# Start addresses of TensorE's operands, and where the last activation of the last expert is transposed

## The chip, the cores and the metric

The kernel runs on one core of a Trainium2 chip. The metric is the time of one launch on the device, in microseconds. Engines: TensorE (PE in the profile, its weight loads PEld), VectorE (DVE), ScalarE (ACT), GpSimd (POOL), and SyncE (SP), which here only issues DMAs. On-chip memory has 128 partitions; byte addresses below are those within a partition.

## The reference

Two layers of an encoder on 256 tokens of width 1024, in float32: a mixer (convolution, differential attention, gated linear attention side by side), then a feed-forward part, then a gated per-layer embedding. In layer 0 the feed-forward part is dense SwiGLU; in layer 1 it is a mixture of eight experts, two for each token. The part that matters here:

```python
def swiglu(h, w_gu, w_down):
    g, u = jnp.split(h @ w_gu, 2, axis=-1)
    return (jax.nn.silu(g) * u) @ w_down
...
    def expert_block(args):
        xb, e = args
        return swiglu(xb, w_gu[e], w_down[e])       # w_gu 1024 x 7168, w_down 3584 x 1024
    ys = lax.map(expert_block, (xs, block_e)).reshape(m_rows, d)
    out = jnp.zeros((t, d), jnp.float32).at[row_tok].add(ys.astype(jnp.float32) * row_w[:, None])
```

## The kernel before

**Products.** Every large product is done in three float32r matmuls (`products`, lines 309 to 313): high part of x by high part of w (L311), high by low (L312), low by high (L313). The activations are the stationary operand (128 columns, 512 bytes), the weights the moving one (up to 512 columns, 2048 bytes).

**The stream of weights.** 411 tiles of 1 MB (128 partitions x 2048 floats) are numbered through the kernel. SyncE loads tile c into `raw[c % 6]` once VectorE has read tile c - 6 (`load_tile`). ScalarE copies it to `w_hi[c % 3]` as float32r once TensorE has used tile c - 3 (`split_hi`, L296). VectorE subtracts, giving `w_lo[c % 3]` (`split_lo`, L302). TensorE waits for that (`tile`) and signals `tile_used`. Each engine runs its own list, in order, and they meet only in semaphores.

**The experts.** Each of 8 experts has 7 blocks of 512 hidden columns. A block is `gate_up` (four tiles, 48 matmuls: gate into bank 0, up into bank 1), `down` of the block before (two tiles, 24 matmuls into banks 4 and 5), and `act_T` (four transposes of the block's activation into bank 2). In between, ScalarE takes the silu of the gate (`gate_of`), VectorE multiplies (`mult`, L1261, signals m_act), and after the transposes ScalarE copies the high part to `ff_hi` (`upper_T`, L751) and VectorE the low part to `ff_lo` (`lower_T`, L1265, signals m_lo). The first block of an expert also scatters the rows of the expert before (L1714, L1716, stationary `pickT`), the sixth gathers the rows of the next (L1700).

**The end.** The last expert's last block has no gate_up beside it. In order: `gate_up`, `down(T_MOE + 8, g, g)`, `act_T(g + 1)`, then `last_down`, which reads the activation just transposed. It does column half s = 0 of both tiles first and signals m_half, so that ScalarE can copy that half out (`expert_out_hi(0)`); then s = 1. After it come `last_scatter`, the norm and the per-layer gate. On ScalarE the split of the gate's first tile (T_MOE + 0) stands ahead of `upper_T(g_end)`, on VectorE that tile's `split_lo` ahead of `lower_T(g_end)`.

**Addresses.** Arrays are laid out in the order in which they are declared, each at the next multiple of 32 bytes; `raw`, the first, starts at byte 16512, which is 128 modulo 512. `xb_lo` is in two pieces that lie inside `z`, and its two halves are used for k = 0 to 3 and 4 to 7. The narrow tiles (272 columns, block b = 3 of `in_proj`, two in each layer) lie in w_hi and w_lo with 1088 bytes from one `kk` to the next; each kk has six matmuls (two row tiles by three products).

Of the kernel before, what the change touches and what calls it, by code (L numbers as in the profile page):

```python
# [18 lines left out]
P = 128  # L19
F32 = mybir.dt.float32  # L20
F32R = mybir.dt.float32r
I32 = mybir.dt.int32
ALU = mybir.AluOpType
ACT = mybir.ActivationFunctionType
# [54 lines left out]


K_ID, K_IOTA, K_RANK, K_REV, K_ONES, K_MEAN = (P * i for i in range(6))
K_MASK = 6 * P
# [34 lines left out]
def build(nc, x, p, norm_mix_g, w_in, conv_w, conv_b, conv_ln_g, conv_ln_b, diff_lambda, diff_subln_g,  # L117
          gla_w_gate2, gla_b_gate, gla_norm_g, w_out, norm_ffn_g, ffn_w_gu, ffn_w_down, router_w,
          moe_w_gu, moe_w_down, ple_w_up, ple_w_gate, ple_norm_g, final_norm_g, consts, out):
    with ExitStack() as ctx:  # L120
        def sb(name, shape, dt=F32):
            return ctx.enter_context(nc.sbuf_tensor(name, [P] + shape, dt))
# [3 lines left out]


        raw = sb("raw", [RING, TILE])
        w_hi = sb("w_hi", [SPLIT, TILE], F32R)
        w_lo = sb("w_lo", [SPLIT, TILE], F32R)  # L130
        cst = sb("cst", [K_END])
        h = sb("h", [TT, D])

        with nc.sbuf_tensor("xb_hi", [P, KC, SEQ], F32R) as xb_hi:
            pass
        xn = sb("xn", [TT, D])
        x_hi = sb("x_hi", [KC, SEQ], F32R)
        x_lo = sb("x_lo", [KC, SEQ], F32R)
        with (nc.sbuf_tensor("z_front", [P, C_DV], F32), nc.sbuf_tensor("xb_lo0", [P, 4, SEQ], F32R) as xb_lo0,
              nc.sbuf_tensor("z_mid", [P, D_IN - 4 * SEQ], F32), nc.sbuf_tensor("xb_lo1", [P, 4, SEQ], F32R) as xb_lo1):  # L140
            pass
        z = sb("z", [TT, D_IN])
        uT = sb("uT", [2, TAPS - 1 + SEQ])
        yc = sb("yc", [2, SEQ])
# [19 lines left out]
        pt = sb("pt", [DEPTH, TT, PLE])  # L164
        p_hi = sb("p_hi", [2, SEQ], F32R)
        p_lo = sb("p_lo", [2, SEQ], F32R)
        ff_hi = sb("ff_hi", [512], F32R)
        ff_lo = sb("ff_lo", [512], F32R)
        zeros = sb("zeros", [512], F32R)
        rw = sb("rw", [KC, N_EXP])  # L170
# [7 lines left out]
        again_t = sb("again_t", [1], I32)  # L178
        pickT = sb("pickT", [SEQ], F32R)

# [16 lines left out]
        xe_hi, xe_lo = (a[:, 0:4, :].rearrange("p k (m n) -> p (k m) n", m=2) for a in (x_hi, x_lo))  # L197
        y_hi, y_lo = (a[:, 4:8, :].rearrange("p k n -> p (k n)") for a in (x_hi, x_lo))
        ps = ctx.enter_context(nc.psum_tensor("ps", [P, 8, 512], F32))

# [274 lines left out]
        def _(act):  # L475
# [272 lines left out]

            def upper_T(m):
                act.wait_ge(m_T, m)  # L750
                nc.scalar.activation(ff_hi[:, :], ps[:, 2, :], ACT.Copy).then_inc(m_hi, 1)  # L751

# [20 lines left out]
            def gather_block(n, g, more):  # L773
# [9 lines left out]
                if more:  # L783
                    expert_rows_hi(n + 1)
                split_hi(act, T_MOE + 11, g)

# [19 lines left out]
            split_hi(act, T_MOE + 0, g_end)  # L806
            upper_T(g_end)
            act.wait_ge(m_half, 1)
# [24 lines left out]
        def _(dve):  # L833
# [428 lines left out]

            def lower_T(m):
                dve.wait_ge(m_hi, m)
                nc.vector.tensor_tensor(ff_lo[:, :], ps[:, 2, :], ff_hi[:, :].bitcast(F32),  # L1265
                                        ALU.subtract).then_inc(m_lo, 1)
# [22 lines left out]
            def gather_block(n, g, more):  # L1289

                split_lo(dve, T_MOE + 6, g)
                lower_T(g + 1)
                if more:
                    dve.wait_ge(m_pickT, n + 1)
                    picks(n + 1)
                for c in range(7, 11):
                    split_lo(dve, T_MOE + c, g)
                mult(g + 2, T_MOE + 7, g)
                if more:
                    expert_rows_lo(n + 1)  # L1300
                split_lo(dve, T_MOE + 11, g)

# [18 lines left out]
            split_lo(dve, T_MOE + 0, g_end)  # L1321
            lower_T(g_end)
            expert_out_lo(again * N_EXP + N_EXP)
# [24 lines left out]
        def _(pe):  # L1348
# [405 lines left out]

            def down(c, r, m, start=False, stop=False):
                pe.wait_ge(m_lo, m + 2)
                for half in range(2):
                    wh, wl = tile(c + half, r)
                    wh, wl = (w.rearrange("p (k m n) -> p k m n", k=2, m=2) for w in (wh, wl))
                    for kk in range(2):  # L1760
                        k = 2 * half + kk
                        for s in range(2):
                            ins = products(ps[:, 4 + s, :], ff_hi[:, k * P:(k + 1) * P], ff_lo[:, k * P:(k + 1) * P],
                                           wh[:, kk, s, :], wl[:, kk, s, :], start and k == 0, stop and k == 3)
                    ins.then_inc(tile_used, 1)

            def last_down(c, r, m):

                pe.wait_ge(m_lo, m + 2)
                tiles = [[w.rearrange("p (k m n) -> p k m n", k=2, m=2) for w in tile(c + half, r)] for half in range(2)]  # L1770
                for s in range(2):
                    for half in range(2):
                        wh, wl = tiles[half]
                        for kk in range(2):
                            k = 2 * half + kk
                            ins = products(ps[:, 4 + s, :], ff_hi[:, k * P:(k + 1) * P], ff_lo[:, k * P:(k + 1) * P],
                                           wh[:, kk, s, :], wl[:, kk, s, :], False, k == 3)
                        if s:
                            ins.then_inc(tile_used, 1)
                    if s == 0:  # L1780
                        ins.then_inc(m_half, 1)

# [40 lines left out]
            gate_up(T_MOE + 4, g, g + 1)  # L1823
            down(T_MOE + 8, g, g)
            act_T(g + 1)
            g = g0 + (N_MB - 1)
# [29 lines left out]
```

## Time and profile before

| | |
|---|---|
| Median of 3 runs | 1544.15 us (1540.29 to 1545.76) |
| The profiled execution, its time | 1544.53 us |
| its span, first to last instruction | 1542.7 us |
| TensorE busy | 1498.7 us (97%), 6889 matmuls |
| VectorE, ScalarE busy | 1207.4 us (78%), 1008.4 us (65%) |
| DMA | 434.29 MB, 282 GB/s over the span |
| Matmuls of 128x512 with ff_hi stationary (L311) | 536, mean 399 ns |

Matmuls are pipelined, so that the durations of successive ones overlap; the pace is the distance of their starts. The chain of work that ended last is followed back from the last instruction. In the tables by line, `ps<-w_hi,x_hi` is a matmul with w_hi moving and x_hi stationary. TensorE's clock is granted in full (2.4 GHz) or at half (1.2 GHz) here.

### The profile page before, as it was taken

How to read it: one execution, taken by the hardware profiler on the slowest of the kernel's cores; microseconds unless marked ns; L12 is line 12 of the kernel's file. 1: busy time of each engine (PE TensorE's matmuls, PEld its weight loads, DVE VectorE, ACT ScalarE, POOL GpSimd, SP SyncE). 2: the span in 40 equal slices, each digit the busy share in tenths (PEclk: the TensorE clock that was granted, in tenths of full speed). 3: DMA queues.
4: the chain of work that ended last, by engine and by line, in shares of the span. 5: the costliest groups of instructions: out<-in, count | busy, mean ns of one | idle time of the engine just before them, and what ended most of it. 6: DMA issues, size and time to landing. Idle time of an engine off the chain costs nothing.

```text
span 1542.7 us, 19669 instructions
## 1 busy us (share of the span) xinstructions
PE 1498.7 (97%) x6889; PEld 1227.3 (80%) x6889; DVE 1207.4 (78%) x983; ACT 1008.4 (65%) x917; POOL 13.3 (1%) x25
## 2 busy tenths in 40 slices
PE   7989999999989999999999999999999999999986
PEld 6877888877877788888888888888888888888865
DVE  5876444456877888988888898898898888888874
ACT  5656344366756777777667767777677767777754
POOL 3000000000000000000000000000000000000000
PEclk9989999999989999999999999999999999999998
DMA  9614665545424999999999999999999999999950
GB/s 335 201 55 152 202 190 177 188 154 164 163 80 146 332 373 351 349 358 361 333 354 371 337 344 370 332 350 373 339 353 359 363 338 352 366 341 351 361 215 28
DMA packets 198648, 434.29 MB, mean 282 GB/s; under 512 B 7571, under 2 KB 32345, under 8 KB 198617
## 3 DMA queue, kind: packets, MB, share of 16 engines
q1 hardware_dynamic: 197224, 431.13, 79.1%
q0 software_dynamic: 1248, 2.69, 0.5%
q8 instruction: 19, 0.31, 0.1%
q10 hardware_dynamic: 144, 0.07, 0.0%
q14 instruction: 13, 0.10, 0.0%
HBM read 432.80 MB, written 1.05 MB: 281 GB/s over the span
## 4 chain that ended last, share of the span: by engine, by line
PE 95%; DVE 2%; ACT 2%; issue 1%; DMA 0%; SPq 0%; DVEq 0%; ACTq 0%
PE ps L311 29%; PE ps L312 29%; PE ps L313 29%; PE ps L1350 3%; PE ps L1700 2%; PE ps L1481 1%; PE ps L1714 0%; PE ps L1716 0%; ACT w_hi L296 0%; PE ps L1486 0%; DMA h<-x_d 0%; DVE w_lo L302 0%; ACT xb_hi L501 0%; DVE z L971 0%; DVE x_lo L983 0%
## 5 line engine op out<-in xcount | busy, mean ns | idle before, releaser
L302 DVE TENSOR_TENSOR w_lo<-raw,w_hi 128x2048 fp32r<-128x2048 f32 (+1 forms) x411 | 935.8, 2281 | 224.8 <-ACT w_hi L296 223.8
L296 ACT ACTIVATE w_hi<-raw 128x2048 fp32r<-128x2048 f32 (+1 forms) x411 | 783.7, 1909 | 315.5 <-PE ps L313 313.6
L311 PE MATMUL ps<-w_hi,x_hi 128*128 128x512 f32 (+1 forms) x1184 | 472.7, 399 | 10.0 <-DVE w_lo L302 3.4
L312 PE MATMUL ps<-w_lo,x_hi 128*128 128x512 f32 (+1 forms) x1184 | 464.3, 392 | 0.0
L313 PE MATMUL ps<-w_hi,x_lo 128*128 128x512 f32 (+1 forms) x1184 | 463.7, 392 | 0.0
L311 PEld LDWEIGHTS ps<-w_hi,x_hi 128*128 128x128 f32 x1184 | 225.3, 190 | 57.4 <-issue 6.8
L313 PEld LDWEIGHTS ps<-w_hi,x_lo 128*128 128x128 f32 x1184 | 224.9, 190 | 49.0
L312 PEld LDWEIGHTS ps<-w_lo,x_hi 128*128 128x128 f32 x1184 | 225.4, 190 | 44.9
L311 PE MATMUL ps<-w_hi,ff_hi 128*128 128x512 f32 x536 | 214.0, 399 | 6.1 <-DVE ff_lo L1265 4.7
L312 PE MATMUL ps<-w_lo,ff_hi 128*128 128x512 f32 x536 | 213.3, 398 | 0.0
L313 PE MATMUL ps<-w_hi,ff_lo 128*128 128x512 f32 x536 | 213.1, 398 | 0.0
L311 PEld LDWEIGHTS ps<-w_hi,ff_hi 128*128 128x128 f32 x536 | 101.5, 189 | 30.7 <-DVE w_lo L302 4.9
L313 PEld LDWEIGHTS ps<-w_hi,ff_lo 128*128 128x128 f32 x536 | 101.4, 189 | 24.7
L312 PEld LDWEIGHTS ps<-w_lo,ff_hi 128*128 128x128 f32 x536 | 101.5, 189 | 24.1
L311 PE MATMUL ps<-w_hi,xb_hi 128*128 128x512 f32 x208 | 82.8, 398 | 0.0
L312 PE MATMUL ps<-w_lo,xb_hi 128*128 128x512 f32 x208 | 81.3, 391 | 0.0
L313 PE MATMUL ps<-w_hi,xb_lo 128*128 128x512 f32 x208 | 81.3, 391 | 0.0
L747 ACT ACTIVATE z<-ps 128x512 f32<-128x512 f32 x56 | 33.6, 599 | 45.2 <-PE ps L313 45.1
L1350 PE MATMUL ps<-cst,z 128*128 128x128 f32 x356 | 52.3, 273 | 3.2 <-DVE z L971 1.4
L1350 PEld LDWEIGHTS ps<-cst,z 128*128 128x128 f32 x356 | 42.9, 140 | 15.2 <-DVE z L971 2.7
L866 DVE SCALAR_TENSOR_TENSOR yc<-uT,vcol,yc 128x256 f32<-128x256 f32 x120 | 49.7, 479 | 0.1
L313 PEld LDWEIGHTS ps<-w_hi,xb_lo 128*128 128x128 f32 x208 | 39.0, 188 | 9.0
(236 smaller groups left out, 821.8 us busy)
## 6 DMA issues: line engine op xcount, KB each, us to landing
raw<-moe_w_gu_d SPq DMA_DIRECT2D x224, 1024.0 KB, 5.3
raw<-moe_w_down_d SPq DMA_DIRECT2D x112, 1024.0 KB, 5.4
raw<-ffn_w_gu_d SPq DMA_DIRECT2D x44, 512.0 KB, 4.6
raw<-w_in_d SPq DMA_DIRECT2D x20, 1024.0 KB, 6.0
raw<-ffn_w_down_d SPq DMA_DIRECT2D x10, 1024.0 KB, 4.9
raw<-w_out_d SPq DMA_DIRECT2D x8, 1024.0 KB, 5.1
raw<-ple_w_gate_d SPq DMA_DIRECT2D x8, 1024.0 KB, 5.3
raw<-w_in_d SPq DMA_DIRECT2D x4, 544.0 KB, 9.4
```

The lines of the kernel that those rows point to most:

```text
L296: nc.scalar.activation(w_hi[:, c % SPLIT, 0:w], raw[:, c % RING, 0:w], ACT.Copy).then_inc(hi_ready, 1)
L302: nc.vector.tensor_tensor(w_lo[:, c % SPLIT, 0:w], raw[:, c % RING, 0:w], w_hi[:, c % SPLIT, 0:w].bitcast(F32), ALU.subtract).then_inc(lo_ ...
L311: nc.tensor.matmul(acc, xh, wh, start=start, stop=False)
L312: nc.tensor.matmul(acc, xh, wl, start=False, stop=False)
L313: return nc.tensor.matmul(acc, xl, wh, start=False, stop=stop)
L747: nc.scalar.activation(silu_g[:, :], ps[:, 0, :], ACT.Silu).then_inc(m_silu, 1)
L866: ins = nc.vector.scalar_tensor_tensor(out=yc[:, j, :], in0=src, scalar=w, in1=yc[:, j, :], op0=ALU.mult, op1=ALU.add)
L1350: return nc.tensor.transpose(dst, src, ident[0:n, 0:n])
L1481: nc.tensor.matmul(score(t, c, i), qT[c * DH:(c + 1) * DH, i, t * P:(t + 1) * P], kT[c * DH:(c + 1) * DH, i, 0:n], start=i % per_bank == 0 ...
L1700: ins = nc.tensor.matmul(ps[:, 6 + k // 4, (k % 4) * P:(k % 4 + 1) * P], xn[:, t, k * P:(k + 1) * P], pick[:, t, :], start=t == 0, stop=t ...
```

## The change

It has two parts. First, the arrays that TensorE reads in products are declared in another order and padded, so that each starts at a multiple of 512 bytes:

| array | start modulo 512 before | after |
|---|---|---|
| raw, w_hi, w_lo, cst | 128 | 0 |
| x_hi, x_lo, xn, xb_hi, xb_lo (k 0 to 3), z | 64 | 0 |
| xb_lo (k 4 to 7) | 128 | 0 |
| ff_hi, ff_lo, p_hi, p_lo, zeros, pickT | 480 | 0 |
| h | 64 | 448 |

A row of z has 11328 bytes, so its second row, with ff and pick, starts at 64 more in both (128 before, 64 after).

Second, in the last expert `act_T(g + 1)` moves from behind `down` to between its two tiles; the high and low parts go to `end_hi` and `end_lo`, which are p_hi and p_lo. On VectorE `mult` moves ahead of the split of tile 10 and `lower_T` ahead of the split of tile 11; on ScalarE `upper_T` goes ahead of the split of tile 11. `last_down` does the first tile whole and then the second, and signals m_half after the last product of s = 0, six matmuls before its end.

```diff
+LINE = 128
+TO_LINE = 96
+Z_PAD = -(C_DV + 4 * SEQ + D_IN - 4 * SEQ) % LINE
+Z_END = -(TT * D_IN) % LINE
...
+        sb("to_line", [TO_LINE])
         raw = sb("raw", [RING, TILE])
         w_hi = sb("w_hi", [SPLIT, TILE], F32R)
         w_lo = sb("w_lo", [SPLIT, TILE], F32R)
-        cst = sb("cst", [K_END])
-        h = sb("h", [TT, D])
...
         x_lo = sb("x_lo", [KC, SEQ], F32R)
+        ff_hi = sb("ff_hi", [512], F32R)
+        ff_lo = sb("ff_lo", [512], F32R)
+        p_hi = sb("p_hi", [2, SEQ], F32R)
+        p_lo = sb("p_lo", [2, SEQ], F32R)
+        zeros = sb("zeros", [512], F32R)
...
-              nc.sbuf_tensor("z_mid", [P, D_IN - 4 * SEQ], F32), nc.sbuf_tensor("xb_lo1", [P, 4, SEQ], F32R) as xb_lo1):
+              nc.sbuf_tensor("z_mid", [P, D_IN - 4 * SEQ + Z_PAD], F32), nc.sbuf_tensor("xb_lo1", [P, 4, SEQ], F32R) as xb_lo1):
             pass
         z = sb("z", [TT, D_IN])
+        sb("z_end", [Z_END])
+        pickT = sb("pickT", [SEQ], F32R)
+        cst = sb("cst", [K_END])
+        h = sb("h", [TT, D])
...
+        end_hi, end_lo = (a[:, :, :].rearrange("p j n -> p (j n)") for a in (p_hi, p_lo))
...
@@ ScalarE
-            def upper_T(m):
+            def upper_T(m, hi=ff_hi):
                 act.wait_ge(m_T, m)
-                nc.scalar.activation(ff_hi[:, :], ps[:, 2, :], ACT.Copy).then_inc(m_hi, 1)
+                nc.scalar.activation(hi[:, :], ps[:, 2, :], ACT.Copy).then_inc(m_hi, 1)
...
                 if more:
                     expert_rows_hi(n + 1)
+                else:
+                    upper_T(g + 2, end_hi)
                 split_hi(act, T_MOE + 11, g)
...
             split_hi(act, T_MOE + 0, g_end)
-            upper_T(g_end)
             act.wait_ge(m_half, 1)
...
@@ VectorE
-                for c in range(7, 11):
+                for c in range(7, 10):
                     split_lo(dve, T_MOE + c, g)
-                mult(g + 2, T_MOE + 7, g)
                 if more:
+                    split_lo(dve, T_MOE + 10, g)
+                    mult(g + 2, T_MOE + 7, g)
                     expert_rows_lo(n + 1)
+                else:
+                    mult(g + 2, T_MOE + 7, g)
+                    split_lo(dve, T_MOE + 10, g)
+                    lower_T(g + 2, end_hi, end_lo)
                 split_lo(dve, T_MOE + 11, g)
...
             split_lo(dve, T_MOE + 0, g_end)
-            lower_T(g_end)
...
@@ TensorE
-            def down(c, r, m, start=False, stop=False):
+            def down(c, r, m, start=False, stop=False, between=None):
...
                     ins.then_inc(tile_used, 1)
+                    if between and half == 0:
+                        between()
...
             def last_down(c, r, m):
 
                 pe.wait_ge(m_lo, m + 2)
...
+                for half in range(2):
+                    wh, wl = tile(c + half, r)
+                    wh, wl = (w.rearrange("p (k m n) -> p k m n", k=2, m=2) for w in (wh, wl))
+                    for s, kk in ((0, 0), (0, 1), (1, 0), (1, 1)):
+                        k = 2 * half + kk
+                        ins = products(ps[:, 4 + s, :], end_hi[:, k * P:(k + 1) * P], end_lo[:, k * P:(k + 1) * P],
+                                       wh[:, kk, s, :], wl[:, kk, s, :], False, k == 3)
+                        if (s, k) == (0, 3):
+                            ins.then_inc(m_half, 1)
+                    ins.then_inc(tile_used, 1)
...
             gate_up(T_MOE + 4, g, g + 1)
-            down(T_MOE + 8, g, g)
-            act_T(g + 1)
+            down(T_MOE + 8, g, g, between=lambda: act_T(g + 1))
```

## Rows read from the trace of the kernel before

**Rows 1.** Page: span, TensorE's busy time, the chain by engine.

```profile
span 1542.7 us, 19669 instructions
PE 1498.7 (97%) x6889; PEld 1227.3 (80%) x6889; DVE 1207.4 (78%) x983; ACT 1008.4 (65%) x917; POOL 13.3 (1%) x25
...
PE 95%; DVE 2%; ACT 2%; issue 1%; DMA 0%; SPq 0%; DVEq 0%; ACTq 0%
```

**Rows 2.** Windows: stretch, length, busy time (count) by engine, clock, DMA, GB/s.

```profile
540.00:550.00 10.00, 10.00 (x47) 8.15 (x46) 9.18 (x6) 6.95 (x6) 0.00 (x0) 1.00 1.04 394
...
494.90:1486.90 992.00, 991.22 (x4539) 813.88 (x4537) 863.59 (x506) 711.20 (x485) 0.00 (x0) 1.00 0.97 351
```

**Rows 3.** Timeline, TensorE, last expert: start, duration, engine, line, operands, count.

```profile
1470.20 0.39 PE L312 MATMUL ps<-w_lo,x_hi 128*128 128x512 f32 x1
...
1480.95 0.39 PE L311 MATMUL ps<-w_hi,ff_hi 128*128 128x512 f32 x1
...
1486.57 0.60 PE L1350 MATMUL ps<-cst,z 128*128 128x128 f32 x4
```

**Rows 4.** Timeline, TensorE, at the half clock: last down and per-layer gate.

```profile
1492.43 0.63 PE L312 MATMUL ps<-w_lo,ff_hi 128*128 128x512 f32 x1
...
1495.84 0.63 PE L311 MATMUL ps<-w_hi,ff_hi 128*128 128x512 f32 x1
...
1508.30 0.63 PE L312 MATMUL ps<-w_lo,x_hi 128*128 128x512 f32 x1
...
1513.42 0.47 PE L312 MATMUL ps<-w_lo,x_hi 128*128 128x512 f32 x1
```

**Rows 5.** Groups by line and shape: count, busy us, mean ns, idle before.

```profile
L311 PE MATMUL ps<-w_hi,x_hi 128*128 128x512 f32 x1152 | 463.6, 402 | 10.0 <-DVE w_lo L302 3.4 <-DVE x_lo L983 3.3 <-DVE x_lo L850 3.2
...
L311 PE MATMUL ps<-w_hi,ff_hi 128*128 128x512 f32 x536 | 214.0, 399 | 6.1 <-DVE ff_lo L1265 4.7 <-DVE ff_lo L1138 1.4
...
L311 PE MATMUL ps<-w_hi,xb_hi 128*128 128x512 f32 x208 | 82.8, 398 | 0.0
...
L311 PE MATMUL ps<-w_hi,x_hi 128*128 128x272 f32 x32 | 9.1, 285 | 0.0
```

**Rows 6.** Timeline, TensorE: the four matmuls with zeros moving.

```profile
145.51 1.09 PE L1640 MATMUL ps<-zeros,x_hi 128*128 128x512 f32 x4
```

**Rows 7.** Timeline, TensorE, narrow tile: first matmuls of kk 0, 2, 3, next tile.

```profile
50.29 0.29 PE L311 MATMUL ps<-w_hi,x_hi 128*128 128x272 f32 x1
...
51.81 0.28 PE L311 MATMUL ps<-w_hi,x_hi 128*128 128x272 f32 x1
...
52.55 0.28 PE L311 MATMUL ps<-w_hi,x_hi 128*128 128x272 f32 x1
...
53.30 0.28 PE L311 MATMUL ps<-w_hi,x_hi 128*128 128x272 f32 x1
```

**Rows 8.** Timeline, VectorE and TensorE, first block of the second expert.

```profile
638.12 6.99 DVE L302 TENSOR_TENSOR w_lo<-raw,w_hi 128x2048 fp32r<-128x2048 f32 x3
...
640.66 0.39 PE L311 MATMUL ps<-w_hi,x_hi 128*128 128x512 f32 x1
```

**Rows 9.** Timeline, ScalarE, around the last activation.

```profile
1486.76 1.91 ACT L296 ACTIVATE w_hi<-raw 128x2048 fp32r<-128x2048 f32 x1 [0.89 <-PE ps L313]
1488.58 0.58 ACT L751 ACTIVATE ff_hi<-ps 128x512 fp32r<-128x512 f32 x1
```

**Rows 10.** Timeline, VectorE, around the last activation.

```profile
1478.09 4.55 DVE L302 TENSOR_TENSOR w_lo<-raw,w_hi 128x2048 fp32r<-128x2048 f32 x2 [0.94 <-ACT w_hi L296]
1483.11 2.29 DVE L302 TENSOR_TENSOR w_lo<-raw,w_hi 128x2048 fp32r<-128x2048 f32 x1 [0.46 <-ACT w_hi L296]
1485.32 0.68 DVE L1261 TENSOR_TENSOR z<-z,ps 128x512 f32<-128x512 f32 x1
...
1490.91 0.68 DVE L1265 TENSOR_TENSOR ff_lo<-ps,ff_hi 128x512 fp32r<-128x512 f32 x1
```

**Rows 11.** Timeline, TensorE: last down's start, last scatter's start.

```profile
1491.84 0.79 PE L311 MATMUL ps<-w_hi,ff_hi 128*128 128x512 f32 x1 [4.68 <-DVE ff_lo L1265]
...
1499.65 0.39 PE L1727 MATMUL ps<-x_hi,pickT 128*128 128x512 f32 x1
```

More of the change, by code:

```diff
@@ L164, in build @@
         pt = sb("pt", [DEPTH, TT, PLE])
[L165 to L169, printed above, removed]
         rw = sb("rw", [KC, N_EXP])
@@ L178, in build @@
         again_t = sb("again_t", [1], I32)
-        pickT = sb("pickT", [SEQ], F32R)
         vrows = kx_half[:, :, :, :].rearrange("p t a n -> p (t a) n")[:, 0:DEPTH, :]
@@ L1261, in mult, with lower_T @@
                 nc.vector.tensor_tensor(ff[:, :], silu_g[:, :], ps[:, 1, :], ALU.mult).then_inc(m_act, 1)
-            def lower_T(m):
+            def lower_T(m, hi=ff_hi, lo=ff_lo):
                 dve.wait_ge(m_hi, m)
-                nc.vector.tensor_tensor(ff_lo[:, :], ps[:, 2, :], ff_hi[:, :].bitcast(F32),
+                nc.vector.tensor_tensor(lo[:, :], ps[:, 2, :], hi[:, :].bitcast(F32),
                                         ALU.subtract).then_inc(m_lo, 1)
@@ L1765, in down @@
                     ins.then_inc(tile_used, 1)
+                    if between and half == 0:
+                        between()
             def last_down(c, r, m):
                 pe.wait_ge(m_lo, m + 2)
[L1770 to L1781, printed above, removed]
+                for half in range(2):
[8 more added lines that the diff above has]
+                    ins.then_inc(tile_used, 1)
             def first_block(n, g):
```

## The prediction

> **What bounds the kernel.** I read the page's busy shares and the chain that ended last first: the reader is to see that TensorE is busy for 1498.7 of 1542.7 us and that 95% of the chain lies on it, on the three matmuls of `products` [rows 1]. Next the page's slices and the windows: in the expert stage (494.9 to 1486.9 us, 64% of the span) TensorE has under 1 us of idle time, its clock is granted in full, and the DMA engines are busy for 97% of the time at 351 GB/s [rows 2]. Only waits on TensorE's path, or the pace of its matmuls, can move the end.
>
> So I took the pace from starts in the timeline, since the durations (0.39 us) overlap. With x_hi/x_lo stationary, 47 steps take 1480.95 - 1470.20 = 10.75 us: 228.7 ns each. With ff_hi/ff_lo stationary, 24 steps take 1486.57 - 1480.95 = 5.62 us: 234.2 ns [rows 3]. Where the clock is at its lower level (1.2 GHz), twelve steps with x stationary take 1513.42 - 1508.30 us, 426.7 ns, and eight with ff stationary take 1495.84 - 1492.43 us, 426 ns [rows 4]: 512 columns at one a cycle, with no surplus and no difference. At 2.4 GHz one a cycle would be 213.3 ns. The surplus of 15.4 ns (x) and 20.9 ns (ff) exists at the full clock only, so it looks like a feed of operands that can't quite keep up, which is what a start address could touch. The steps don't depend on what ScalarE and VectorE do beside them.
>
> **Part 1, the addresses.** Both operands of the products change. Byte starts modulo 512: x_hi, x_lo, xb_hi and half of xb_lo 64 to 0 (the other half 128 to 0); ff, p, zeros and pickT 480 to 0; w_hi and w_lo, the moving ones, 128 to 0. How many matmuls (each row of the group stands for the three lines of `products`): 3 x 1152 + 3 x 32 + 3 x 208 = 4176 with x or xb, 3 x 536 = 1608 with ff [rows 5]; by the code 2 tiles of 24 with p, and 9 times 8 in the scatters with pickT, 120 together.
>
> (a) The 480s. 480 is 32 past a multiple of 64; 64 and 128 are not. The ff pace is 5.5 ns over the x pace with the same moving arrays [rows 3], and four matmuls with x stationary and zeros (480) moving stand (1.09 - 0.39)/3 = 233 ns apart, also slower [rows 6]. It can't be told from this whether the offset or the high place in the partition does it, but the change takes both away. Gain: 1608 x 5.5 = 8.8 us, and 120 x 5.5 = 0.7 us for p and pickT.
>
> (b) From 64 or 128 to 0. No row has TensorE's large operands at 0, so this is bounded. Below: xb_lo's two halves (64 and 128) share one pace, which says nothing changes: 0. Nearest row with a difference: the narrow tiles (272 columns, one `kk` every 1088 bytes, so moving starts are 128, 192, 256, 320 modulo 512). The twelve steps of kk = 0 and 1 take 1.52 us, the six of kk = 2 0.74, the six of kk = 3 0.75 [rows 7]; the second tile repeats it with 1.51, 0.74 and 0.75. The kk at 256, the only multiple of 256, is the shortest both times: 123.3 ns against 4.53 us / 36 = 125.8 ns. That is 2.5 ns a matmul. I take 2.5 for each matmul. If it goes with the bytes streamed, 2048 against 1088, it is 4.7. Upper end: all of the 15.4. A loss isn't excluded either: with both operands at 0 the two reads could collide; against it, half of the xb_lo matmuls already have both at 128 and run at the same pace.
> Sum: 4176 x 2.5 = 10.4, 1608 x 2.5 = 4.0, 120 x 2.5 = 0.3 us. With (a): 24.2 us. TensorE is idle for 44 us in all [rows 1], nearly all outside the expert stage, around the mixers; the 864 x-products outside the experts and the FFN lie partly ahead of such waits, and 864 x 2.5 = 2.2 us is halved: -1.1. Part 1: 23.1 us.
>
> The Trainium skill speaks against part 1. SBUF — State Buffer, Specifications, gives lines of 16 bytes, and 64, 128 and 480 are all multiples of 16; Operand start alignment asks only for a multiple of the element size. By that (a) and (b) are zero, and the ff pace of 234.2 against 228.7 contradicts it unless something else makes it. TensorE: Matmul & The Clock Gate, Back-to-back issue gap, gives N/2.4 + 2.5 = 216 ns for 512 columns; by that some 13 ns of each x matmul are recoverable.
>
> Who must keep up. The tightest tile, once per expert, is the fourth of an expert's first block: the first of three splits in a row is done at 638.12 + 2.29 = 640.41, and TensorE takes it at 640.66 [rows 8]: 0.25 us. From that block's start to this tile lie 36 matmuls, so 2.5 ns each eat 0.09 us; a stall begins at about 7 ns. A plain block has 15.1 us of VectorE work (6 splits of 2.29, and 0.68 and 0.69 for mult and lower_T [rows 8, 10]) against 17 us of TensorE, no bound. Other edits: the transposes' identity and h move too, with 128-column fp32 matmuls; nothing in the rows says that they care. DMA: a plain block wants 6.29 MB in about 17 us, 370 GB/s; the window at 540 us reaches 394 [rows 2]. At 2.5 to 5 ns a matmul the demand grows by 1.5 to 2.5%: below it.
>
> **Part 2, the last activation.** Now: the last whole block's down ends at 1486.57, then four transposes; ScalarE has a split queued ahead of upper_T (1486.76 to 1488.67) and copies until 1489.16; VectorE splits, then does lower_T, 1490.91 to 1491.60; TensorE starts the last down at 1491.84 [rows 3, 9 to 11]. It then runs its first ten matmuls at the lower clock, and ends at 1499.65 [rows 4, 11]: 7.81 us where 24 x 234.2 ns are 5.62.
> After, step by step, on the same clock: mult goes ahead of split 10 on VectorE. Split 9 ends at 1482.64, mult (0.68 us) at 1483.3 [rows 10]. Down's first half ends at 1480.95 + 12 x 0.2342 = 1483.76, so TensorE's new wait (m_act) is met 0.5 us early; what is queued behind it is the second half of down. Transposes 1483.76 to 1484.1; second half to 1486.92. ScalarE: split 10 is done when VectorE begins its own at 1483.11; upper_T now waits until 1484.4 and ends at 1485.0; behind it are queued split 11 (to 1486.9; now it could begin at 1484, so about 1 us later) and the gate tile's. VectorE: split 10 to 1485.40, lower_T to 1486.1, split 11 from 1486.9 to 1489.2. TensorE: last_down starts at 1486.92 with no wait, as lower_T is 0.9 us early; its second half needs split 11 at 1489.73, 0.5 us late for a stall. It ends at 1492.55, against 1499.65: 7.1 us (4.9 of waiting, 2.2 of clock). If a queue ahead is late by over 0.5 us, that much comes back. The own buffers end_hi/end_lo are needed since the second half of down still reads ff_hi; p_hi and p_lo are free by then.
> What follows moves as a whole: m_half now comes 6 matmuls (1.4 us) ahead of the end, not 12, and upper and lower copies of the output take 0.60 + 0.69 = 1.3 us: just hidden, at worst 0.2 us. The wait for the second half of the output stays. Ends: 4.7 (the wait alone) and 7.1; I take 7.1 since without the gap nothing lowers the clock. The gate's first matmuls also run at 1.2 GHz, 13 x 0.2 = 2.6 us [rows 4]; that stretch may come out longer or shorter, plus or minus 1.4 us.
>
> **Sum**: 23.1 + 7.1 = 30.2 us. The profiled execution took 1544.53 us against a median of 1544.15, 0.4 us apart: 1544.5 - 30.2 = 1514.
>
> **Rivals.**
> - Only the 480s matter (xb_lo's halves speak for it): 9.5 + 7.1 = 16.6 us, 1528.
> - The gain goes with bytes: 4080 x 4.7 + 96 x 2.5 = 19.4, 1608 x 10.2 = 16.4, 120 x 10.2 = 1.2, less 2.0, with 7.1: 42.1 us, 1502.
> - The feed keeps up altogether, 213 ns. Then a block of 72 products would take 1.24 us less and want 400 GB/s; the DMA queue becomes the bound at 394: 15.97 us against 16.98, 56 blocks, 56.6 us; outside the experts 1488 x 15.4 and 264 x 20.9 ns, 28 us less 2; with 7.1 it is 90 us, 1454. For it: no surplus at 1.2 GHz. Against it: the narrow tile at 256 still stands 123.3 where its columns want 113.3.
> - Addresses don't matter, something else slows ff (it is written while others read it, say): the tail alone, 1537. Against it: zeros, written once at the start, is slow too [rows 6]. This is what the skill's 16-byte lines (SBUF — State Buffer) would give.
> - Slower: both reads of TensorE start at the same offset and collide, each matmul paying at least what the 480s pay now, 5.5 ns: 4176 x 5.5 = 23.0 us lost, and ff no better than now; with the tail 15.9 us slower, 1560. It turns into a loss from 1.7 ns a matmul on. The xb_lo half at 128 with w_hi at 128 speaks against it.
>
> **How the numbers follow.** Forecast 0.34; 480s only 0.24; with bytes 0.18; full feed 0.08; tail alone 0.07; collision 0.05; the rest (a stall in the tail with nothing from addresses) 0.04. The range reaches from a little below the bytes case, 1492, to between 480s-only and the tail alone, 1534: what is left out is the full feed, the tail alone, the collision. Over 0.3% (4.6 us, about what a measurement of this kernel can tell from no change): faster 0.90, same 0.04, slower 0.06.
>
> **What would show it.** Starts with ff stationary should stand as far apart as with x, both at about 226; 229 means 480s only, 224 bytes, below 220 the feed; the narrow tiles should show no shorter kk. At the end of the last expert no wait of 4.7 us for ff_lo, full clock through last_down, and transposes in the middle of a down. Wrong if the x pace rises, if TensorE begins to wait for w_lo once per expert, or if ScalarE waits for raw.

## The result and the profile after

The changed kernel takes 1518.22 us (median of 4 runs, 1514.46 to 1520.58), the kernel before 1544.09 us beside it (4 runs, 1540.29 to 1545.76). The ratio is 0.9825, with a 95% interval of 0.9808 to 0.9842: 25.9 us less by the medians, where 30.2 were forecast. The profiled execution took 1520.58 us.

The page of the changed kernel: span, busy time, two of the costliest groups (busy us, mean ns, idle before with its releaser).

```profile
span 1518.8 us, 19670 instructions
PE 1480.0 (97%) x6889; PEld 1225.9 (81%) x6889; DVE 1205.2 (79%) x983; ACT 1009.0 (66%) x917; POOL 13.3 (1%) x25
...
PE 94%; DVE 3%; ACT 2%; issue 0%; DMA 0%; SPq 0%; DVEq 0%; ACTq 0%
...
L310 DVE TENSOR_TENSOR w_lo<-raw,w_hi 128x2048 fp32r<-128x2048 f32 (+1 forms) x411 | 933.8, 2280 | 208.5 <-ACT w_hi L304 207.2
L304 ACT ACTIVATE w_hi<-raw 128x2048 fp32r<-128x2048 f32 (+1 forms) x411 | 784.4, 1910 | 300.6 <-PE ps L321 299.2
```

The number of matmuls is that of [rows 1]; TensorE's busy time fell by 18.7 us, and it is still the bound. ScalarE waits for TensorE, not for `raw`. The three lines of `products` are now L319 to L321. The windows, columns as in [rows 2], show the expert stage with the same 4539 matmuls in 977.2 us instead of 992.0, at 356 GB/s instead of 351, and ten microseconds of it at 401 instead of 394: the DMA queue hadn't been at its limit.

```profile
494.40:1471.60 977.20, 976.42 (x4539) 812.80 (x4538) 861.23 (x507) 711.86 (x485) 0.00 (x0) 1.00 0.98 356
540.00:550.00 10.00, 10.00 (x48) 8.29 (x47) 9.02 (x6) 7.62 (x6) 0.00 (x0) 1.00 1.03 401
```

TensorE's timeline in the last expert, which answers to [rows 3] and [rows 11]: second matmul of the last gate_up, first of the down, the transposes, the down again, last_down, last_scatter.

```profile
1455.03 0.39 PE L320 MATMUL ps<-w_lo,x_hi 128*128 128x512 f32 x1
...
1465.71 0.39 PE L319 MATMUL ps<-w_hi,ff_hi 128*128 128x512 f32 x1
...
1468.43 0.60 PE L1363 MATMUL ps<-cst,z 128*128 128x128 f32 x4
1468.79 0.47 PE L319 MATMUL ps<-w_hi,ff_hi 128*128 128x512 f32 x1
...
1471.62 0.39 PE L319 MATMUL ps<-w_hi,p_hi 128*128 128x512 f32 x1
...
1477.06 0.39 PE L1740 MATMUL ps<-x_hi,pickT 128*128 128x512 f32 x1
...
1478.63 0.50 PE L1742 MATMUL ps<-x_lo,pickT 128*128 128x512 f32 x1 [0.16 <-DVE x_lo L1238]
```

With x stationary 47 steps take 10.68 us, 227.2 ns each; with ff 12 steps take 2.72 us, 226.7; the 24 of last_down, from p_hi, 5.44 us, 226.7. The two paces of before (229 and 234) have become one. There is no wait at 1471.62, and last_down runs at the full clock. VectorE and ScalarE at that place, which answers to [rows 9] and [rows 10]:

```profile
1467.35 0.68 DVE L1270 TENSOR_TENSOR z<-z,ps 128x512 f32<-128x512 f32 x1
1467.95 2.28 DVE L310 TENSOR_TENSOR w_lo<-raw,w_hi 128x2048 fp32r<-128x2048 f32 x1
1470.15 0.68 DVE L1274 TENSOR_TENSOR p_lo<-ps,p_hi 128x512 fp32r<-128x512 f32 x1
1471.50 4.56 DVE L310 TENSOR_TENSOR w_lo<-raw,w_hi 128x2048 fp32r<-128x2048 f32 x2 [0.67 <-ACT w_hi L304]
```

```profile
1469.07 0.60 ACT L759 ACTIVATE p_hi<-ps 128x512 fp32r<-128x512 f32 x1 [1.24 <-PE ps L1363]
1469.56 1.91 ACT L304 ACTIVATE w_hi<-raw 128x2048 fp32r<-128x2048 f32 x1
```

`mult` (L1270) is done at 1468.03, 0.4 us before the transposes; `lower_T` (L1274) at 1470.83, 0.8 us before last_down; the last split's w_lo at 1471.50 + 2.28 = 1473.78, 0.56 us before the second half of last_down (1471.62 + 12 x 0.2267 = 1474.34).

The span by stretches, from the starts of TensorE's matmuls (us). "FFN" is from the first matmul with xb_hi stationary to the last one with ff_lo in that layer. "MoE" is from the first matmul of the first expert to the last one with x_hi stationary in the last gate_up, "last expert's end" from there to the first matmul of last_scatter. Kernel names are those of the experiments.

| kernel | to the FFN | FFN | to the MoE | MoE | last expert's end | rest | span |
|---|---|---|---|---|---|---|---|
| before | 133.6 | 192.06 | 169.2 | 985.62 | 19.15 | 43.1 | 1542.7 |
| changed | 135.2 | 189.16 | 170.1 | 970.83 | 11.80 | 41.7 | 1518.8 |
| e1, addresses alone | 130.4 | 189.19 | 168.4 | 970.78 | 19.55 | 41.6 | 1519.9 |
| e2, order alone | 132.8 | 192.02 | 169.2 | 985.64 | 12.14 | 43.1 | 1535.0 |
| e3, all at 128 | 132.2 | 189.15 | 168.5 | 970.94 | 11.80 | 41.8 | 1514.3 |
| e9, three pads | 132.0 | 189.16 | 168.5 | 971.02 | 11.80 | 41.8 | 1514.3 |
| e11, changed again | 132.0 | 189.16 | 168.5 | 970.82 | 11.80 | 41.7 | 1514.0 |

MoE, FFN and the last expert's end repeat to about 0.2 us wherever their addresses and order are the same. The first column doesn't: it has 135.2 and 132.0 for one and the same kernel, and this is TensorE's clock. In the window from 40 to 80 us the changed kernel has 202 matmuls at a mean clock of 0.91 in the one profile and 221 at 1.00 in the other. There the lower clock fell partly on the start, where TensorE waits most of the time: the granted clock is 0.94 from 0 to 15 us and 0.97 from 15 to 40, against 1.00 and 1.00 in the first profile. Changed kernel first, then e11:

```profile
40.00:80.00 40.00, 40.00 (x202) 33.75 (x201) 31.66 (x63) 26.07 (x46) 0.00 (x0) 0.91 0.52 174
```

```profile
40.00:80.00 40.00, 40.00 (x221) 34.12 (x219) 33.30 (x62) 27.11 (x47) 0.00 (x0) 1.00 0.49 167
```

So totals of single executions differ by some 3 us for nothing in the code, and I rest the reasons on stretches and paces.

### The profile page after: what moved, and what is told of

It is laid out like the page before. It is cut to its first block, busy times and chain, and to the rows that moved or that the text cites. A ratio compares the mean times of both kernels' runs of the same rounds, so it can differ in the third digit from the quotient of the medians.

```text
span 1518.8 us, 19670 instructions
## 1 busy us (share of the span) xinstructions
PE 1480.0 (97%) x6889; PEld 1225.9 (81%) x6889; DVE 1205.2 (79%) x983; ACT 1009.0 (66%) x917; POOL 13.3 (1%) x25
## 4 chain that ended last, share of the span: by engine, by line
PE 94%; DVE 3%; ACT 2%; issue 0%; DMA 0%; SPq 0%; DVEq 0%; ACTq 0%
PE ps L319 29%; PE ps L321 29%; PE ps L320 29%; PE ps L1363 3%; PE ps L1713 2%; PE ps L1494 1%; ACT w_hi L304 0%; PE ps L1729 0%; PE ps L1727 0%; DVE w_lo L310 0%; PE ps L1499 0%; DMA h<-x_d 0%; DVE yc L875 0%; DVE x_lo L859 0%; ACT xb_hi L509 0%
## 5 line engine op out<-in xcount | busy, mean ns | idle before, releaser
L319 PE MATMUL ps<-w_hi,x_hi 128*128 128x512 f32 (+1 forms) x1184 | 471.4, 398 | 10.0 <-DVE w_lo L310 3.4
L321 PE MATMUL ps<-w_hi,x_lo 128*128 128x512 f32 (+1 forms) x1184 | 463.5, 391 | 0.0
L319 PEld LDWEIGHTS ps<-w_hi,x_hi 128*128 128x128 f32 x1184 | 226.1, 191 | 56.4 <-issue 7.0
L321 PEld LDWEIGHTS ps<-w_hi,x_lo 128*128 128x128 f32 x1184 | 225.7, 191 | 47.3
L319 PE MATMUL ps<-w_hi,ff_hi 128*128 128x512 f32 x528 | 206.2, 391 | 1.4 <-DVE ff_lo L1147 1.4
L321 PE MATMUL ps<-w_hi,ff_lo 128*128 128x512 f32 x528 | 205.6, 389 | 0.0
L320 PE MATMUL ps<-w_lo,ff_hi 128*128 128x512 f32 x528 | 205.4, 389 | 0.0
L319 PEld LDWEIGHTS ps<-w_hi,ff_hi 128*128 128x128 f32 x528 | 99.1, 188 | 21.9 <-DVE ff_lo L1147 1.7
L321 PEld LDWEIGHTS ps<-w_hi,ff_lo 128*128 128x128 f32 x528 | 99.1, 188 | 20.7
L319 PE MATMUL ps<-w_hi,xb_hi 128*128 128x512 f32 x208 | 82.1, 395 | 0.0
L321 PE MATMUL ps<-w_hi,xb_lo 128*128 128x512 f32 x208 | 81.0, 390 | 0.0
L321 PEld LDWEIGHTS ps<-w_hi,xb_lo 128*128 128x128 f32 x208 | 39.0, 188 | 8.3
```

The source lines that it names most:

```text
L319: nc.tensor.matmul(acc, xh, wh, start=start, stop=False)
L320: nc.tensor.matmul(acc, xh, wl, start=False, stop=False)
L321: return nc.tensor.matmul(acc, xl, wh, start=False, stop=stop)
```

## The experiments

**The two parts by themselves.** Theory: they add up, 14.8 us of MoE from the pace and 7 from the end. Rival: one makes the other possible.

e1 is the changed kernel with the old `last_down`, `act_T(g + 1)` behind `down`, and `upper_T`/`lower_T`/`mult` where they were:

```diff
-            down(T_MOE + 8, g, g, between=lambda: act_T(g + 1))
+            down(T_MOE + 8, g, g)
+            act_T(g + 1)
```

> The new addresses with the order of before. The changed kernel's trace has 226.7 ns between starts with x as with ff stationary. Theory (addresses and order add up): 226.7 ns everywhere; the wait of 4.7 us for ff_lo and the half clock after it stay; some 17 us faster than before, 1527. Rival (part of what is put down to the addresses comes with the order): less than 14 us.

e2 is the reverse: the array order and starts of the kernel before, with the new order of work (some of its lines against the changed kernel).

```diff
-        sb("to_line", [TO_LINE])
...
+        cst = sb("cst", [K_END])
+        h = sb("h", [TT, D])
```

> The old addresses with the new order of the last expert. Theory: the paces stay at 229 (x) and 234 ns (ff), no wait for ff_lo, full clock through the last down; 7.1 us faster, 1537. Rival (the saving needs the faster pace, or comes back later): under 5 us.

e1: 1523.07 us against 1548.06 for before on its chip, ratio 0.9849 (0.9831 to 0.9866). e2: 1537.67, ratio 0.9940 (0.9923 to 0.9956). The table separates the two: e1 takes all of the MoE's 14.8 us and the FFN's 2.9, and nothing of the end, e2 7.0 us of the end and nothing else. (The end of e1 is even 0.4 us longer than before: 13 matmuls of its last_down run at the lower clock, not ten.)

The medians say more than that, and what is over stays open. e1 gained 25.0 us where 17 were expected, e2 10.4 where 7.1 were. e3 below, which differs from the changed kernel by one pad and has its stretches, gained 32.1 against 25.9 for the changed kernel. The seven launches of the kernel before on the chip of e1, e2, e3 and e5 took 1545.73 to 1548.40 us at a mean granted clock of 0.984; those beside the changed kernel took 1540.29 to 1545.76, and the profiled one had 0.986. No profile shows where the slower ones lost their time, so the sizes here are those of the stretches, which don't go by the chip: e2's MoE there is 985.64 us, that of before 985.62.

TensorE's timeline in e1 still has the wait, last_down with ff_hi:

```profile
1464.63 0.60 PE L1357 MATMUL ps<-cst,z 128*128 128x128 f32 x4
...
1469.90 0.79 PE L318 MATMUL ps<-w_hi,ff_hi 128*128 128x512 f32 x1 [4.67 <-DVE ff_lo L1272]
```

and in e2 it has none, though 24 matmuls still take 1491.81 - 1486.18 = 5.63 us, 234.6 ns each:

```profile
1486.18 0.40 PE L312 MATMUL ps<-w_hi,p_hi 128*128 128x512 f32 x1
...
1491.81 0.39 PE L1733 MATMUL ps<-x_hi,pickT 128*128 128x512 f32 x1
```

In the MoE and the end the parts add: 14.8 + 7.0 + 0.35 for the end's own matmuls at the better pace.

**Is it the multiple of 512?** In e3 one pad is left out, and everything moves back by 384 bytes, to 128 modulo 512:

```diff
-        sb("to_line", [TO_LINE])
```

> The changed kernel with the pad ahead of raw left out: every operand of a product starts at 128 modulo 512, moving and stationary alike. Theory A (what counts is that both operands start at the same place modulo 512): 226.7 ns as in the changed kernel, 1518. Theory B (a multiple of 512 itself counts): 229 ns for x as before; ff at 229 as well since it is no longer off 64; about 10 us slower than the changed kernel, 1528. The narrow tiles tell too: the kk with the shortest pace is set by moving start minus stationary start under A.

1515.95 us, ratio 0.9798 (0.9782 to 0.9814); the paces and the stretches are those of the changed kernel. The multiple of 512 isn't needed. That leaves the difference of the two starts, or "a multiple of 64". e7 decides: the pad of 96 floats becomes 104, and everything is at 32 modulo 512, like the 480s no multiple of 64.

```diff
-TO_LINE = 96
+TO_LINE = 104
```

> The changed kernel with every operand of a product 32 bytes on, at 32 modulo 512 and no multiple of 64. Theory (only the difference counts): 226.7 ns throughout, as in the changed kernel. Rival (a start off a multiple of 64 costs, as the prediction had it): 230 ns or more.

1518.83 us, last_down again 24 steps in 5.44 us, MoE 971.01. So 0, 32 and 128 modulo 512 are equally good, as long as the moving and the stationary operand have the same start. (e4, e6, e7, e8 and e10 were launched once each; I read their paces, not their totals.)

```profile
1469.84 0.39 PE L319 MATMUL ps<-w_hi,p_hi 128*128 128x512 f32 x1
...
1475.28 0.39 PE L1740 MATMUL ps<-x_hi,pickT 128*128 128x512 f32 x1
```

**Step (a) of the prediction by itself.** e5 is the kernel before with 32 bytes ahead of p_hi, so that ff, p, zeros and pickT go from 480 to 0 and stay where they are in the partition.

```diff
         pt = sb("pt", [DEPTH, TT, PLE])
+        sb("pad", [8])
         p_hi = sb("p_hi", [2, SEQ], F32R)
```

> The kernel before with one pad of 32 bytes ahead of p_hi: p, ff, zeros and pickT start at 0 modulo 512 and stay in their high place; nothing else moves, order as before. Theory (the offset costs 5.5 ns a matmul, not the place): ff at 229 ns or a little under, x stays at 229, 8 to 9 us faster, 1535. Rival (the high place costs it): ff stays at 234 ns, no change of time.

1541.75 us, ratio 0.9958 (0.9942 to 0.9975). The 229 ns did not come: the mean of some 1500 steps with ff stationary is 232.6 ns, 1.5 under before. In the last down 24 steps take 5.57 us:

```profile
1482.56 0.39 PE L312 MATMUL ps<-w_hi,ff_hi 128*128 128x512 f32 x1
...
1488.13 0.60 PE L1351 MATMUL ps<-cst,z 128*128 128x128 f32 x4
```

In its trace the MoE fell by only 1.5 us (984.10), FFN by 0.4 and the last expert's end by 0.6. The medians are 6.3 us apart, and the interval begins at 3.9; what of this isn't in these 2.5 us is the same open surplus as in e1 and e2. ff at 0 is hardly better than at 480 while w is at 128.

**Which differences are good?** Three kernels give each stationary array its own start, with w at 0, by pads in the new layout (e4 shown; in floats, 4 bytes each).

```diff
+        sb("pad_xn", [32])
...
+        sb("pad_x", [112])
...
+        sb("pad_ff", [48])
...
+        sb("pad_p", [72])
```

> The changed kernel with w_hi and w_lo at 0 and the stationary arrays at several places modulo 512: x at 64, xb at 128, ff at 256, p at 32. Written as moving start less stationary start modulo 512: x 448, xb 384, ff 256, p 480. So far: difference 0 gives 226.7 ns, 64 gives 229.1, 128 gives 232.6, 160 gives 234.1. Theory A1 (what counts is the distance, either way round): x 229, xb 232.6, ff 234 or more, p 227 to 229. Theory A2 (only a moving start behind the stationary one in the line costs): x, xb and p near 227. Theory B (multiples of 512 for the moving operand alone): all at 226.7.

e4: 1542.14 us (before 1544.61 on that chip). x at 64 takes 233.3 ns, xb at 128 232.6, ff at 256 226.7, p at 32 233.0. None of the three theories held: A1 wanted 229 for x, 234 or more for ff and 227 to 229 for p, A2 about 227 for x, xb and p, B 226.7 throughout.

```profile
1475.67 0.39 PE L325 MATMUL ps<-w_lo,x_hi 128*128 128x512 f32 x1
...
1486.63 0.39 PE L324 MATMUL ps<-w_hi,ff_hi 128*128 128x512 f32 x1
...
1492.59 0.39 PE L324 MATMUL ps<-w_hi,p_hi 128*128 128x512 f32 x1
...
1498.18 0.39 PE L1745 MATMUL ps<-x_hi,pickT 128*128 128x512 f32 x1
```

x from 1475.67 to 1486.63: 47 steps of 233.2 ns; p from 1492.59 to 1498.18: 24 of 232.9. The x pace is new: w 128 with x 64 (before) gives 229, w 0 with x 64 gives 233. The sign of the difference counts. Write d = (moving start - stationary start) modulo 256: +64 is 64, -64 is 192.

> The same with x at 192, xb at 320, ff at 384, p at 448, the moving arrays at 0: differences x 320, xb 192, ff 128, p 64. Under the theory that the difference alone sets the pace: ff 232.6 and p 229.1, as measured with these differences at other addresses (moving at 128). Under A1 xb 234 or more and x 234 or more. The narrow tiles were shortest at a difference of 192; if that holds for 512 columns, xb is under 229.

e6: 1536.27 us. x at 192, d = -192 = 64: 229.2 ns, that of before. ff at 384, d = 128: 232.6, that of e5. p at 448, d = -448 = 64: 228.9. So the same d gives the same pace at other addresses, as expected. xb at 320, d = 192: 233.3, where the narrow tiles had led me to expect under 229; that missed. The 24 steps with p:

```profile
1487.03 0.39 PE L324 MATMUL ps<-w_hi,p_hi 128*128 128x512 f32 x1
...
1492.52 0.40 PE L1745 MATMUL ps<-x_hi,pickT 128*128 128x512 f32 x1
```

> The new array order and the new order of the last expert, with pads so that the moving arrays start at 0 modulo 512 and the stationary ones at: x 480, xb 256, ff 32, p 0. Theory (the pace goes by the difference of moving and stationary start modulo 256): xb (difference 256) 226.7 ns, p (0) 226.7, ff (difference 480, that is 224) about 233, as measured with few samples, and x (difference 32, a new point) between 226.7 and 229.1. With three quarters of the products on x and xb, the total lies at 1524 to 1530 us. Rival one (modulo 512): xb at 256 is not as fast as p at 0. Rival two (an offset of 32 from a multiple of 64 costs by itself): x 232 or more. A pace under 226.7 for x would mean that an equal start is not the best there is.

e8: 1546.82 us; its MoE, 995.07, is 9.5 us longer than that of before. xb at 256: 227.0 as expected. ff at 32: 233.1 as expected. x at 480, d = 32: 233.2 where I had expected something under 229.1, so rival two's number came, though e7 excludes its reason. The total of 1524 to 1530 missed with it.

```profile
1480.35 0.39 PE L325 MATMUL ps<-w_lo,x_hi 128*128 128x512 f32 x1
...
1491.30 0.39 PE L324 MATMUL ps<-w_hi,ff_hi 128*128 128x512 f32 x1
...
1494.10 0.60 PE L1368 MATMUL ps<-cst,z 128*128 128x128 f32 x4
```

x: 47 steps in 10.95 us, 233.0 ns; ff: 12 steps in 2.80 us.

All kernels together (mean of the steps at the full clock, first matmul after a pause left out; the 227.2 to 227.4 of x, xb and e4's ff include the slower first steps of a run, whose median is 227):

| d | seen with | ns a matmul |
|---|---|---|
| 0 | changed, e3, e7, e9: x, xb, ff, p; e4: ff; e8: xb, p | 226.7 to 227.4 |
| 32 | e8: x | 233.2 |
| 64 | before, e2, e5: x; e6: x, p | 228.9 to 229.2 |
| 128 | e5: ff; e6: ff; e4: xb | 232.6 |
| 160 | before, e2: ff | 234.1 |
| 192 | e4: x; e6: xb | 233.3 |
| 224 | e8: ff; e4: p | 233.0 to 233.1 |

d = 96 wasn't tried with 512 columns, and 32 with one array only.

**Place in the partition, and the cheapest form.** e9 keeps the array order of before and the new order of the last expert, and adds three pads: w at 128, x and xb at 384 (d = 256, that is 0), ff and p at 128.

```diff
+        sb("pad_x", [80])
...
-              nc.sbuf_tensor("z_mid", [P, D_IN - 4 * SEQ], F32), ...
+              nc.sbuf_tensor("z_mid", [P, D_IN - 4 * SEQ + 112], F32), ...
...
+        sb("pad_p", [88])
```

> The array order of the kernel before with three pads only (80 floats ahead of xn, 112 in z_mid, 88 ahead of p_hi), so that the moving arrays start at 128 modulo 512, x, xb and their parts at 384 (difference 256) and ff, p, zeros, pickT at 128 (difference 0); ff and p stay high in the partition, as before; new order of the last expert. Theory (only the difference modulo 256 counts): all paces 226.7 ns and the time of the changed kernel, ratio 0.981 to 0.984 to before. Rival (the place in the partition counts, ff far above the moving arrays): ff over 226.7, at 229 to 232.7, which is 4 to 10 us more than the changed kernel.

> The changed kernel once more, beside the pad version on the same chip. Expected 1515 to 1521 us, ratio to before 0.981 to 0.984, and within 0.1% of the pad version if only the difference of starts counts; if the place in the partition counts, the pad version is 4 to 10 us slower than this.

e9: 1515.98 us, ratio 0.9805 (0.9789 to 0.9821); e11, the changed kernel beside it, 1517.79, ratio 0.9824 (0.9808 to 0.9840). The medians are 0.12% apart (0.1% expected), with overlapping intervals. All stretches agree within 0.2 us. So ff high in the partition costs nothing, two starts 256 apart modulo 512 are as good as equal ones, and the moves of `cst`, `h`, ff and p did nothing.

```profile
1450.51 0.39 PE L315 MATMUL ps<-w_lo,x_hi 128*128 128x512 f32 x1
...
1461.18 0.39 PE L314 MATMUL ps<-w_hi,ff_hi 128*128 128x512 f32 x1
...
1463.91 0.60 PE L1358 MATMUL ps<-cst,z 128*128 128x128 f32 x4
```

x: 47 steps in 10.67 us, 227.0 ns. ff: 12 steps in 2.73 us, against 2.72 in the changed kernel.

**Is `mult`'s place needed?** e10 is the changed kernel with the order of the other experts on VectorE:

```diff
-                    mult(g + 2, T_MOE + 7, g)
                     split_lo(dve, T_MOE + 10, g)
+                    mult(g + 2, T_MOE + 7, g)
                     lower_T(g + 2, end_hi, end_lo)
```

> The changed kernel, but in the last expert VectorE does its split of tile 10 ahead of mult, as in all other experts. Theory: TensorE now waits in the middle of the last whole block's down for m_act, since the transposes it does there need mult: mult ends some 2.28 us later, so the transposes start at about 1470.9 instead of 1468.4 and the last scatter comes about 2.4 us later; last_down itself starts without a wait. 1520 to 1523 us where the changed kernel takes 1518. Rival (there is slack in the transposes and the place of mult doesn't matter): no change, and the wait stays under 0.3 us.

1516.69 us in the one execution, where 1520 to 1523 were expected; the four of e11 took 1515.73 to 1518.71, the profiled one 1515.73. The wait came: the transposes wait 2.21 us for `mult`, in the middle of the down, and last_scatter is 2.55 us later than in e11 (1474.79 against 1472.24).

```profile
1466.10 0.66 PE L1363 MATMUL ps<-cst,z 128*128 128x128 f32 x4 [2.21 <-DVE z L1270]
...
1469.35 0.39 PE L319 MATMUL ps<-w_hi,p_hi 128*128 128x512 f32 x1
...
1474.79 0.39 PE L1740 MATMUL ps<-x_hi,pickT 128*128 128x512 f32 x1
```

But 1.6 us of it is given back behind: the 96 matmuls of the per-layer gate run at the full clock in e10 and at 0.93 in e11. First e10, then e11:

```profile
1482.80:1504.90 22.10, 22.05 (x96) 17.95 (x96) 8.89 (x12) 8.87 (x14) 0.00 (x0) 1.00 0.00 1
```

```profile
1480.30:1504.00 23.70, 23.64 (x96) 19.10 (x96) 8.85 (x12) 8.85 (x15) 0.00 (x0) 0.93 0.00 1
```

Net, e10's span is 1514.9 us and e11's 1514.0. The wait is as the theory has it, the total isn't: most of the step is given back by the clock, and one profile can't say whether that return is regular. That `mult`'s place is worth anything in the total isn't shown.

## Why the prediction was right, and where its reasons were not

The forecast was 1514 us, and 1518.22 came. Its view of what bounds the kernel and its account of the last expert (part 2) held. The gain from the addresses (part 1) came out nearly in its size, but its reasons, what each single address is worth, were wrong: the size is in good part luck, since the change happened to make all starts equal.

**What bounds the kernel**: held. TensorE's pace set the time; DMA went from 394 to 401 GB/s in the same window and nobody waits for `raw`.

**Part 1, the size.** "The ff pace is 5.5 ns over the x pace" and "I take 2.5 for each matmul" gave 8.0 for ff and 2.5 for x. Measured: 234.1 - 226.7 = 7.4 and 229.1 - 226.7 = 2.4. For the MoE that is 2688 x 2.4 + 1320 x 7.4 = 16.2 us, forecast 2688 x 2.5 + 1320 x 8.0 = 17.3; the stretch gained 14.8. The 1.4 us between are the first steps after each act_T: a gate_up run of 48 takes 10.991 us where it took 11.081, 90 ns less and not 48 x 2.4 = 115, and 25 ns for 56 runs is 1.4 us. FFN gained 2.9 us, where 624 x 2.5 + 264 x 8.0 = 3.7 were in the sum. In the two stretches outside them that lie before the MoE nothing can be told apart from the clock: 1.6 and 0.9 us lost in the profiled run of the changed kernel, 1.6 and 0.7 gained in e11. Of the 4.3 us between the forecast gain and that of the medians, 2.5 lie in the MoE and 0.8 in the FFN; the rest isn't placed.

**Part 1, step (a)**: its reason failed. "480 is 32 past a multiple of 64; 64 and 128 are not": e7 has everything 32 past a multiple of 64 and is as fast as any, and e5, which took away only the 480s, gained 1.5 ns a matmul and not 5.5. What made ff slow was d = 160 from w, against x's 64. That `zeros` was slow as well fits: 480 moving over 64 stationary is d = 160 again; now that group takes 1.07 us for four, 226.7 ns a step.

**Part 1, step (b)**: the number came true and the reason failed. "The kk at 256, the only multiple of 256, is the shortest both times" read the moving start alone. With w at 0, the starts of kk 0 to 3 are 0, 64, 128, 192 modulo 256, none at 256, and kk = 3 is the shortest. In e3, with w at 128 as before and x at 128, the shortest isn't the kk at 256 either but kk = 3, at 320 (0.742 us; 0.755 for the one at 256). Starts of kk 0, 1, 2, 3 and the next tile half in TensorE's timeline, the changed kernel, which answers to [rows 7]:

```profile
49.97 0.28 PE L319 MATMUL ps<-w_hi,x_hi 128*128 128x272 f32 x1
...
50.73 0.28 PE L319 MATMUL ps<-w_hi,x_hi 128*128 128x272 f32 x1
...
51.48 0.29 PE L319 MATMUL ps<-w_hi,x_hi 128*128 128x272 f32 x1
...
52.23 0.28 PE L319 MATMUL ps<-w_hi,x_hi 128*128 128x272 f32 x1
...
52.97 0.28 PE L319 MATMUL ps<-w_hi,x_hi 128*128 128x272 f32 x1
```

0.76, 0.75, 0.75 and then 0.74 us. In both kernels the shortest kk is the one with d = 192 (before 256 - 64, now 192 - 0, in e3 320 - 128), and the wide matmuls are slow just there, 233.3 ns. So the narrow tile wasn't a near row at all: its 2.5 ns were another effect and agreed with the 2.4 by luck. A better reading was at hand: `zeros` over x and w over ff share a difference, 160, and w over x has another, 64.

**"Against it, the halves of xb_lo share one pace"**: it was used against the collision, and the conclusion (no loss) held, more strongly than argued: equal starts are the best there are. But one thing stays open. In the kernel before, the half of xb_lo at 128 had d = 0 for one product in three, and its steps weren't shorter than those of the other half (228.9 and 228.9 ns in the FFN). A single load at d = 0 among two at 64 doesn't gain; I didn't try which of the loads matters.

**Who must keep up**: held, no new wait for w_lo in an expert's first block and none for `raw`.

**Part 2**: held, nearly to the digit. 7.1 us forecast, 7.0 measured alone (e2) and 7.35 with the better pace. `mult` 0.4 us early (forecast 0.5), `lower_T` 0.8 (0.9), split 11 0.56 (0.5). The output's first low part is done at 1477.22, just ahead of its matmul at 1477.28 ("just hidden, at worst 0.2"); the wait of 0.16 us at 1478.63 is the one for the second half, which the prediction left in place (0.23 in the kernel before). The place of the new wait, m_act, was rightly seen as what needs `mult` ahead: e10 has it at 2.21 us. The gate's stretch at the lower clock was 1.3 us cheaper, within the 1.4 given.

**The rivals.** 480s only (1528): excluded by e5 and by the x pace. With bytes (1502) and full feed (1454): excluded by 226.7 ns. Tail alone (1537): that was e2 (1537.67), not this. Collision (1560): the reverse is true. "Both at about 226" for the paces is what came; "the narrow tiles should show no shorter kk" missed, since it rested on step (b).

Of the Trainium skill: the rows show seven differences of starts and paces from 226.7 to 234.1 ns. SBUF — State Buffer (Specifications) has lines of 16 bytes, and all starts here are multiples of 32; a rule by which only those lines count would give one pace, and the trace disagrees. TensorE: Matmul & The Clock Gate (Step-by-step: what each phase is for) says that loading the next weights takes no read bandwidth from the running matmul, the two having ports of their own; by that one wouldn't expect the start of one relative to the other to matter, and the table by d shows that it does, by 2.4 to 7.4 ns in 227. The same page (Back-to-back issue gap) gives N/2.4 + 2.5, 216 ns for 512 columns, as the isolated gap of a single matmul at the full clock; here, with a load for each matmul, the best pace measured is 226.7.

## What to carry to other kernels

Where TensorE streams float32r with a new stationary operand for each matmul, give the moving and the stationary arrays the same start modulo 256 bytes; pads are enough, and neither a round number nor the order of the arrays mattered here. Read the pace as the distance of starts and keep it apart by operand pair: two paces for the same shape in one kernel are a sign, and the pair's difference of starts, not one operand's address, is the thing to list beside them. Where an activation of the last block has no work beside it, transpose it in the middle of the product before, into its own buffer, and move everything that it needs on the other engines ahead of their next long instruction.

## What the runs showed of the hardware

- The distance of starts of 128x512 float32r matmuls, each with its own load, depends on d, the difference of the two starts modulo 256: 226.7 ns at 0, 228.9 to 229.2 at 64, 232.6 to 234.1 at 32, 128, 160, 192, 224. It isn't symmetric (64 and 192 differ by 4 ns) and not monotonic. Why wasn't shown; that the two reads meet in the same part of the memory is a guess.
- At the lower clock there is no such difference: in e8, with d = 32, seven steps from 1511.18 to 1514.17 us take 427 ns each; [rows 4] have 426.7 and 426 at d = 64 and 160.

```profile
1511.18 0.63 PE L325 MATMUL ps<-w_lo,x_hi 128*128 128x512 f32 x1
...
1514.17 0.57 PE L326 MATMUL ps<-w_hi,x_lo 128*128 128x512 f32 x1
```

- With 272 columns the differences are 1.3 to 3.2 ns and in another order: 123.5 to 123.7 ns at d = 192, 125.0 to 126.7 at 0, 64 and 128.
- The gain of pace isn't had in the first seven or so steps after four transposes. Medians over 49 such runs: 313, 224, 231, 236, 228, 232, 231 and then 227 ns in the changed kernel; 316, 229, 234, 232, 230 and then 229 in the kernel before.
- A stretch at the lower clock costs what TensorE had to do in it: the same program was 3.2 us apart before the FFN by where it fell, in the profiles of the changed kernel and of e11.
